# The order of the 32 blocks in a prompt's sparse attention: one head's four blocks in turn, or four heads' blocks of one size

## The edit

`block_head` now takes the four blocks of one head in turn, with 4, 2, 3 and 1 key tiles, and then the next head. Since four successive blocks now belong to one head, the output bank of four blocks holds one head's 512 queries in order: O writes its 128 columns at P * i, and the two copies out of the bank (ACT, DVE) are one plain 128x512 piece each where they were four strips of 128 in four heads. Nothing else differs; the number of instructions is the same on each engine.

```diff
         def block_head(x):
-            return x % 16 // 4, 4 * (x // 16) + x % 4
+            return (3, 1, 2, 0)[x % 4], x // 4
...
                 if x >= 3 and (x - 3) % 4 == 3:          # ACT
                     z = x - 3
                     act.wait_ge(s_o, z + 1)
-                    h0, q0 = 4 * (z // 16), P * block_head(z)[0]
-                    nc.scalar.copy(xhi[:, h0:h0 + 4, q0:q0 + P], ps[:, (7, 3)[z // 4 % 2], :].rearrange(
-                        "p (k n) -> p k n", k=4)).then_inc(s_oh, 1)
+                    nc.scalar.copy(xhi[:, z // 4, 0:SEQ], ps[:, (7, 3)[z // 4 % 2], :]).then_inc(s_oh, 1)
...
                     dve.wait_ge(s_oh, z // 4 + 1)         # DVE
-                    h0, q0 = 4 * (z // 16), P * block_head(z)[0]
-                    ve.tensor_tensor(xlo[:, h0:h0 + 4, q0:q0 + P],
-                                     ps[:, (7, 3)[z // 4 % 2], :].rearrange("p (k n) -> p k n", k=4),
-                                     xhi[:, h0:h0 + 4, q0:q0 + P].bitcast(F32), ALU.subtract).then_inc(s_ol, 1)
+                    ve.tensor_tensor(xlo[:, z // 4, 0:SEQ], ps[:, (7, 3)[z // 4 % 2], :],
+                                     xhi[:, z // 4, 0:SEQ].bitcast(F32), ALU.subtract).then_inc(s_ol, 1)
...
                     for k in range(i + 1):                # PE
-                        ins = te.matmul(ps[:, (7, 3)[z // 4 % 2], P * (z % 4):P * (z % 4) + P],
+                        ins = te.matmul(ps[:, (7, 3)[z // 4 % 2], P * i:P * i + P],
```

## What the kernel has to compute

```python
def prompt_attention(q, k, v, qi, ki, wi):
    ...
    def block(i):                       # 128 queries
        sc = indexer_scores(qib, wib, ki)
        sc = jnp.where((key_pos[None, :] <= qpos[:, None])[None], sc, -jnp.inf)
        _, idx = lax.top_k(sc, topk)    # 128 keys per query
        ...
        return sparse_attend(qb, _gather_rows(k, idx), _gather_rows(v, idx), valid)
    out = lax.map(block, jnp.arange(T // QBLOCK))
```

## Baseline

| what | us |
|---|---|
| median of 3 runs | 2321.26 (2321.04 to 2321.99) |
| the profiled execution's own time | 2319.82 |
| its span | 2318.2 |
| PE busy, share of the span | 2247.0, 97% |
| DVE busy | 1791.3, 77% |
| ACT busy | 1018.8, 44% |
| first S of the stage starts | 546.00 |
| ACT's copies of the value rows end, and S of step 2 starts | 549.60, 549.64 |
| S of step 4 starts | 552.24 |
| T behind the last S (step 31) starts | 601.69 |
| last O of the stage ends | 607.55 |
| PE's next work, L2554, starts | 609.03 |

### Its profile

How to read it: one execution, slowest core, us unless ns; L and a number is a source line. 1 busy time by engine, 2 the same in 40 slices (tenths; PEclk the granted TensorE clock), 3 DMA queues, 4 the chain that set the end, 5 groups by cost and what they waited for, 6 DMA issues and landing times.

```text
span 2318.2 us, 47222 instructions
## 1 busy us (share of the span) xinstructions
PE 2247.0 (97%) x17204; PEld 2157.1 (93%) x17206; DVE 1791.3 (77%) x2551; ACT 1018.8 (44%) x1511; POOL 519.6 (22%) x535
## 2 busy tenths in 40 slices
PE   7999999989989999999999999999999999999998
PEld 6869999988659998999999999999999999999998
DVE  5898989997524559787777777877777888787897
ACT  6353444334532225444444444444444555555544
POOL 2435899821450102100100101101001011000000
PEclk9999999999999999999999999999999999999999
DMA  7442232314695453443444444434443587777833
GB/s 263 134 110 76 73 81 82 103 39 123 200 314 160 126 147 89 134 128 101 135 128 121 112 125 132 127 100 138 128 118 113 159 220 204 171 194 187 233 103 105
DMA packets 463698, 320.81 MB, mean 138 GB/s; under 512 B 25627, under 2 KB 438803, under 8 KB 462896
## 3 DMA queue, kind: packets, MB, share of 16 engines
q1 hardware_dynamic: 445776, 277.25, 41.9%
q0 software_dynamic: 17808, 42.07, 7.4%
HBM read 269.56 MB, written 50.54 MB: 138 GB/s over the span
## 4 chain that ended last, share of the span: by engine, by line
PE 74%; DVE 11%; issue 6%; POOL 3%; ACT 3%; DMA 1%; SPq 0%; DVEq 0%; POOLq 0%; ACTq 0%
PE ps L2640 18%; PE ps L2648 18%; PE ps L2645 18%; PE ps L2240 5%; PE ps L2207 3%; POOL y L797 3%; PE ps L2219 3%; PE ps L2244 2%; PE ps L2543 1%; DVE wl L1977 1%; DVE opH L1994 1%; PE ps L2517 1%; DVE ps L1611 1%; PE ps L2367 1%; DVE scS L1654 1%
## 5 line engine op out<-in xcount | busy, mean ns | idle before, releaser
L1946 DVE TENSOR_TENSOR wp<-wr,wp 128x1024 fp32r<-128x1024 f32 x264 | 319.8, 1225 | 187.0 <-ACT wp L1219 184.9
L2640 PE MATMUL ps<-opX,wp 128*128 128x272 f32 x2464 | 360.7, 289 | 2.4 <-ACT t L1246 2.3
L2645 PE MATMUL ps<-opX,wp 128*128 128x272 f32 x2464 | 360.5, 289 | 1.6 <-DVE opX L1922 1.6
L2648 PE MATMUL ps<-opX,wp 128*128 128x272 f32 x2464 | 360.3, 289 | 0.3 <-DVE wp L1946 0.3
L1219 ACT CAST wp<-wr 128x1024 fp32r<-128x1024 f32 x264 | 273.1, 1051 | 180.8 <-DVE wr L1939 139.4
L2207 PE MATMUL ps<-xs,whi 128*128 128x272 f32 (+1 forms) x1856 | 314.3, 292 | 19.1 <-DVE rt L1476 12.0
L2640 PEld LDWEIGHTS ps<-opX,wp 128*128 128x128 f32 x2464 | 329.1, 189 | 2.9 <-ACT t L1246 2.8
L2645 PEld LDWEIGHTS ps<-opX,wp 128*128 128x128 f32 x2464 | 329.3, 189 | 2.0 <-DVE opX L1922 1.9
L2648 PEld LDWEIGHTS ps<-opX,wp 128*128 128x128 f32 x2464 | 329.1, 189 | 0.6 <-DVE wp L1946 0.5
L2207 PEld LDWEIGHTS ps<-xs,whi 128*128 128x128 f32 (+1 forms) x1856 | 264.5, 189 | 23.7 <-DVE rt L1476 14.6
L1977 DVE TENSOR_TENSOR wl<-wr,wh 128x768 fp32r<-128x768 f32 (+1 forms) x192 | 172.6, 900 | 52.8 <-ACT wh L1230 51.9
(11 more groups left out here) (356 smaller groups left out, 3579.2 us busy)
## 6 DMA issues: line engine op xcount, KB each, us to landing
wr<-in_w_gate SPq DMA_DIRECT2D x88, 512.0 KB, 4.5
wr<-in_w_up SPq DMA_DIRECT2D x88, 512.0 KB, 6.9
raw<-in_w_in SPq DMA_DIRECT2D x72, 512.0 KB, 3.8
wr<-in_w_down SPq DMA_DIRECT2D x96, 384.0 KB, 5.6
rawH<-hid_dram SPq DMA_DIRECT2D x21, 816.0 KB, 7.4
raw<-in_w_out SPq DMA_DIRECT2D x32, 512.0 KB, 5.2
xT_dram<-part POOLq DMA_DIRECT2D x24, 544.0 KB, 7.9
hid_dram<-hid SPq DMA_DIRECT2D x88, 136.0 KB, 1.8
```

Of the source, the lines that this page charges most:

```text
L1946: ve.tensor_tensor(w[:, 1, :, :], src[:, :, :], w[:, 0, :, :].bitcast(F32), ALU.subtract).then_inc(s_wlo, 1)
L2640: te.matmul(bank, whi_[:, t, :], op[:, 0, t, :], start=(i in (0, 1, 3) and t == 0), stop=False, skip_group_check=True)
L2645: te.matmul(bank, whi_[:, t, :], op[:, 1, t, :], start=False, stop=False, skip_group_check=True)
L2648: ins = te.matmul(bank, wlo_[:, t, :], op[:, 0, t, :], start=False, stop=(t == kk - 1), skip_group_check=True)
```

## Forecast, written ahead of the run

PE, waiting on the DVE/ACT chain from S(x) to O(x-2), was taken as the bound. Stage 8.2 us plus clock 0.8 made 9.0; 2319.82 became 2328.8, plus 1.4 for the median: 2330.3 us, range 2324.5 to 2336.5.

## On the chip

New time over old: 1.0033, so close to no change.

The changed kernel took 2328.39 us, the median of 7 runs (2326.53 to 2331.51); the kernel before 2320.94 in the 7 runs beside it (2319.87 to 2321.99). The ratio is 1.0033, with a 95% interval of 1.0022 to 1.0045: 7.4 us slower, between 5 and 10. The forecast was 9.0 slower. The profiled execution took 2326.53, its span is 2324.9.

What follows compares the result with a forecast made beforehand.

Steps and rivals of the forecast that it cites:

- The two waits per head: Even steps: PE waits 0.89 us behind the four-tile S and 0.95 behind the three-tile S, for chains of 2.31 and 2.16.
- The loop of 8.13 us: A head's period over its two even steps: 7.91 us plus two restarts of 0.11, against 6.07 of PE work.
- The convolution's copy: ACT, steps 2 to 9: adds 0.53 us to both chains of the second head (9.19) and one of the third (8.66).
- The start and the end: Stage's ends: larger first blocks put S(4)'s end at 556.24; the last part takes 9.1 us, the small last block returning 1.6.
- The sum: Whole stage: start, heads and end reach 615.7 against 607.55, 8.2 us later without the clock.
- The clock's term: Start of the stage: a fall of PE's clock to 1.2 GHz costs 0 to 2.1 us, taken as 0.8.
- Where the waits stand: PE: two waits per head of 0.8 to 1.0 us, both at O for ACT's copy, before three-tile and four-tile O.
- The plain copies: Output bank, ACT and DVE: plain copies in place of strips change -0.4 to 0.2 us, taken as 0.
- PE-bound everywhere: Rival, whole stage: waits go and PE bounds everywhere; 6.4 us earlier, 2314.9; chance 0.07.
- One wait only: Rival, each head: one wait stays, the other hidden by DVE and ACT working ahead; 2324.1 us; chance 0.09.
- the clock's case: Rival, heads with the convolution's copies: the clock falls there too, 3.5 us in each of two heads; 2337; chance 0.09.

Runs made afterwards that it cites:

- moving that copy: Changed kernel with the convolution's copy on ACT placed behind the copy of the transposed rows in its step: 2326.61 us, ratio 1.0023 to the kernel before.
- the second (62.50): The kernel before the change, unedited, profiled once more for the granted clock: stage 62.50 us, S(4) to S(8) 6.59 us.
- the kernel with the copy first: Changed kernel with ACT's copy of T(x-2) put ahead of the exponential of x: 2319.46 us, ratio 0.9994 to the kernel before.
- the deeper pipeline: Changed kernel one step deeper: S(x), T(x-3), O(x-4) on PE, ACT's copy of T(x-3) ahead of the exponential: 2313.63 us, ratio 0.9965 to the kernel before.
- the two mixed orders: Changed kernel (4, 2, 3, 1 tiles), 2328.39 us, and the same with a head's blocks as 4, 3, 2, 1, 2323.90 us, ratio 1.0013 to before.
- the deeper pipeline by size: Kernel before the change, blocks by size, with S(x), T(x-3), O(x-4) and ACT's copy of T ahead of the exponential: 2317.82 us, ratio 0.9977.

## Looking back

### Why the prediction was right

**What bounds it.** The two waits per head are where the prediction put them, the chain 2.32 and 2.18 us long where it said 2.31 and 2.16. The loop of 8.13 us measured 8.14 or 8.15. This step carried the result: S(4) to S(28) takes 50.5 us where it took 42.1. The start is 2.9 us longer and the end 2.9 shorter, both because the large blocks now come first in a head and the small one last.

**The convolution's copy.** 9.19 and 8.66 forecast, 9.24 and 8.69 measured; moving that copy took 1.1 and 0.5 us away again, so the term is shown, not only fitting.

**The start and the end.** From S(0) to S(4) I had 9.17 us (556.24, less 0.86 of the score matmul, less 546.21); it took 9.21. From S(28) to the next stage 11.45, measured 11.64: O(30) starts 8.13 us behind T of step 28 where I had 8.07, and O(30) and O(31) take 1.16 us to the last end where I had 1.03, as I left out the restart of 0.11 behind that wait.

**The sum.** 8.2 us without the clock, reckoned from the first profile of before; against that profile 8.4 were measured, against the second (62.50) 8.9. The launches' 7.4 (5 to 10) holds both. Parts of a profile ahead of the stage and behind it move by more than these differences (last section), so how near the median comes to the forecast is in part luck.

**The clock's term was wrong.** I put 0.8 us on a fall in the start, since the stretch there is thin. In this stage no profile of the changed kernel or of an experiment shows one, and in the kernel before it came once in two profiles. In the changed kernel PE is busy 2.19 us of the 5.30 ahead of the first O (547.60 to 552.90), and the clock behind is 1.00. If anything the fall counts the other way, as the first profile of before carries 0.5 us of it. Without this term the forecast is 2329.5; the measured 2328.4 is 1.1 us below that, inside what the medians move by from one series of runs to the next.

**Where the waits stand.** I said both would be at O for ACT's copy. A part of each is already spent ahead of T, the piece before it on PE, for DVE's scaled rows: 0.21 of 0.90 us, and 0.47 of 0.97. It changes no sum, since O can't start before its own chain ends, but it decides what comes next when that chain is shortened: the 6.9 us of the kernel with the copy first.

**The plain copies** of the output bank, taken as nothing, are next to nothing. By shape, before (us busy, mean ns):

```profile
L1846 DVE TENSOR_TENSOR xs<-ps,xs 128x512 fp32r<-128x512 f32 x8 | 5.5, 682 | 3.5 <-ACT xs L1143 3.5
...
L1143 ACT CAST xs<-ps 128x512 fp32r<-128x512 f32 x8 | 4.7, 594 | 1.2 <-PE ps L2517 1.2
```

and after:

```profile
L1843 DVE TENSOR_TENSOR xs<-ps,xs 128x512 fp32r<-128x512 f32 x8 | 5.5, 690 | 4.0 <-ACT xs L1142 4.0
...
L1142 ACT CAST xs<-ps 128x512 fp32r<-128x512 f32 x8 | 4.8, 596 | 0.9 <-PE ps L2513 0.9
```

**The rivals.** PE-bound everywhere did not come, though PE-bound is what the deeper pipeline gives. The Trainium skill (Perfetto Trace Analysis, Optimization Strategy) says that interleaving regimes with different most-contended engines may help. In these traces it doesn't with a pipeline two blocks deep (71.35 and 65.00 us in the two mixed orders against 62.96), and it does with one three blocks deep: there the mixed order has the shorter stage by 2.1 us. One wait only, and the clock's case, are excluded by the timeline, which has two waits in the head, and by the windows, which have 1.00.

### What to carry to other kernels

Before you reorder blocks of unlike size in a software pipeline, write down the chain from a block's first product to the work that waits behind it, and set against it the work that stands between in the new order, neighbour by neighbour; equal sums per head say nothing. Sizes in groups hide the chain of a large block behind other large work. If a mixed order is wanted, first make the pipeline deep enough or take the foreign link out of the chain: here ACT's copy, which had stood behind the next-but-one block's exponential, was such a link.

### What the runs showed that I had not expected

The pipeline could be made one step deeper without a buffer more. Together with ACT's copy moved first this shortens the stage by 15.7 us in the changed order, 10.6 of them by the copy alone, and by 5.2 in the old one, 3.3 by the copy alone (4.7 and 2.8 against its second profile): both were bound by the order of instructions on ACT and PE, not by an engine.

The stage's length repeats within 0.1 us from one profile to the next in the three kernels profiled twice without a fall of the clock (71.35 and 71.37, 55.68 and 55.69, 57.78 and 57.77), while its start does not: S(0) lay at 544.4 to 547.6 us in most profiles, and at 552.1 and 551.8 in the two of the deeper pipeline by size, whose code ahead of the stage is the same as the kernel before's. In both of these ACT waits early on for the landing of a piece of the first weights (`raw<-in_w_in`), 5.50 and 4.33 us, and goes on at 26.02 and 25.56; in the eight others that show this wait it is 0.21 to 0.55 us and ends by 21.4. Why the piece came late in these two was not tried. What lies behind the stage moves too, between 1708.1 and 1710.4 us. The launches of one series lie 2 to 12 us apart, the fastest from the slowest; that this is where the spread comes from fits, but with one or two profiles of a kernel it isn't shown. A difference of 2 us is therefore read from the stage's own rows.

The granted clock fell behind a thin stretch in one profile of the kernel before and not in the other, with PE busy 1.36 of 3.00 us in that stretch of the program in both. So these runs don't tell what decides it. In the kernels with waits of up to 1.0 us twice a head it stayed at 1.00 through the stage.
